# Moving layer 1's modulation out of the first expert loop, and gathering the overflow block ahead

## The chip, the cores and the metric

One core of one Trainium2 chip runs the whole program in one launch. The metric is the device time of that core in microseconds (us). The engines are PE (TensorE, matrix products), DVE (VectorE), ACT (ScalarE), POOL (GpSimd) and SP (SyncE, which here only issues DMAs and waits). They run side by side, each through its own list of instructions in order, and wait for each other on semaphores.

## The reference

Two layers, each with a token mixer and a mixture of experts, over 512 tokens of width 1024 in float32. Each sub-layer is modulated by a conditioning vector: six rows of 1024 numbers per layer, made by one matrix-vector product with a matrix of 1024 x 6144.

```python
cond = jax.nn.silu(c)
for i in range(DEPTH):                                  # DEPTH = 2
    mod = cond @ ada_w[i] + ada_b[i]
    sh_m, sc_m, g_m, sh_f, sc_f, g_f = jnp.split(mod[:, None, :], 6, axis=-1)
    hm = rms_norm(x, norm_mix_gain[i]) * (1.0 + sc_m) + sh_m
    y = nsa_mixer(hm, ...) if i == 0 else mlstm_mixer(hm, ...)
    x = x + g_m * y
    hf = rms_norm(x, norm_ffn_gain[i]) * (1.0 + sc_f) + sh_f
    x = x + g_f * moe_ffn(hf, router_w, router_b, moe_w_gate[i], moe_w_up[i], moe_w_down[i])
```

Each token goes to 2 of 32 experts; an expert has three matrices (gate, up, down) of 512 x 1024 float32 numbers, 2 MB each.

## The kernel before

**Modulation.** The 6144 columns are worked in 16 blocks of 384. For a block, SP loads 1.5 MB of weights and 1.5 KB of bias (`ada_load`, lines 295 to 301). DVE makes eight multiply-adds, one for each slice of the conditioning vector, each fed by the one before (`ada_products`, L1283). PE sums the result over the partitions by a matmul with a matrix of ones into PSUM bank 7 (`ada_sum`, L547), and ACT copies the sum into `mods`, the tile of 6144 modulation numbers. Layer 0's 16 blocks are made at the start of the program, from two buffers in turn: `ada_buf` ("a") and the first 3072 columns of `arena` ("b"). `arena` otherwise holds the rotated queries of the attention (`qT`) and later the tables of the router. Layer 1's 16 blocks are made inside layer 0's expert loop, one for each pair of experts, through `ada_buf` alone.

**Stages.** Layer 0: projections, attention, output projection (`out_project`, L717: four tiles of 128 tokens, two halves each; DVE's `residual` takes each half out of PSUM and PE reuses a bank two tiles later), the norm (`norm`, scaled by DVE at L1315, shifted by POOL at L462, transposed by PE), routing, and the experts. Layer 1: the norm, the mLSTM projections (24 jobs of one 512-column PSUM bank: 8 for q and k at L828, then the gates, then 8 for v and 8 for o at L845), the mLSTM, the output projection, the norm, routing, the experts.

**Routing.** PE makes the logits, ACT takes the sigmoid and copies a gate row, DVE chooses experts; `place` on PE (L726, L730) counts the tokens, DVE places them into slots (64 a block), and POOL gathers the first blocks.

**Experts.** 32 blocks of 64 token slots, one for each expert, and up to 15 overflow blocks for experts with more tokens. `expert_load` on SP brings the three matrices into one of two slots: gate and up when the gate and up matmuls of the expert that held the slot are done, down when its down matmuls are done. POOL gathers a block's tokens from DRAM into `xb` and stores the results of earlier blocks into `z`, with two buffers for each. PE transposes the block (L747), makes the gate and up products (L759), transposes the hidden block (L769) and makes the down product (L780); DVE and ACT make the activation, and DVE takes the result (`take_y`, L1615). After block 31 the program reads how many overflow blocks there are (two in layer 0 and one in layer 1 in this profile) and loops over them. In that loop POOL waits for the store of block 30, then gathers an overflow block, stores it, waits for that store, and gathers the next. `combine` reads `z` back.

Order around the change: SP's list is one queue, so an issue that waits holds all later issues. In layer 0's loop SP issues, for each pair, one modulation block and then the two experts. DVE's products stand between `hidden` and `take_y`, PE's sum between two expert steps.

Of the kernel before, what the change touches and what calls it, by code (L numbers as in the profile page):

```python
# [21 lines left out]
ALU = mybir.AluOpType  # L22
ACT = mybir.ActivationFunctionType
AX = mybir.AxisListType.X

P = 128
# [30 lines left out]
ADA_FIRST = 6  # L57
assert ADA_BLOCKS * ADA_W == ADA_COLS
# [80 lines left out]
def build_trunk(nc, x, c, ada_w, ada_b, norm_mix_gain, norm_ffn_gain,  # L139
# [12 lines left out]
    with ExitStack() as ctx:  # L152
# [35 lines left out]

        ident = cs[:, C_ID:C_ID + P]
# [3 lines left out]
        gain_tile = [hT[:, 0:D]] + 3 * [ada_buf[:, :, :].rearrange("p k n -> p (k n)")[:, 0:D]]  # L193
# [100 lines left out]
        def _(sp):  # L294
# [14 lines left out]
            def expert_load(l, e_expr, u, before=None, y_before=None):  # L309
# [8 lines left out]
                sp.dma_start(parts[0], gate_rows[:, row, :, :]).then_inc(sem(f"wg_{l}_{u}"), 16)  # L318
                sp.dma_start(parts[1], up_rows[:, row, :, :]).then_inc(sem(f"wu_{l}_{u}"), 16)
                if y_before is not None:  # L320
                    sp.wait_ge(sem(f"y_{l}"), y_before)
                sp.dma_start(parts[2], down_rows[:, row, :, :]).then_inc(sem(f"wd_{l}_{u}"), 16)

            def moe_loads(l):

                sp.wait_ge(sem("w_out_used"), NT * (l + 1))
# [11 lines left out]
                if l == 0:  # L338

                    sp.wait_ge(sem("ffn_gate"), 1)  # L340
                with sp.Fori(1, EXPERTS // 2) as i:
                    if l == 0:
                        ada_load(1, ada_buf[:, :, :], i - 1, "next", i - 1)
                    for u in range(2):
                        expert_load(l, i * 2 + u, u, i * 2 + (u - 1), i * 2 + (u - 1))
                if l == 0:
                    ada_load(1, ada_buf[:, :, :], ADA_BLOCKS - 1, "next", ADA_BLOCKS - 1)

                    sp.wait_ge(sem("ada_read_next"), ADA_BLOCKS + GRANT)
                    sp.dma_start(gain_tile[2], norm_mix_gain[1:2, :].to_broadcast([P, D])).then_inc(sem("norm_gain"), 16)  # L350
# [13 lines left out]
                sp.wait_ge(sem(f"y_{l}"), n_ov + EXPERTS)  # L364
# [38 lines left out]
            sp.wait_ge(sem("ada_read_a"), ADA_BLOCKS // 2 + GRANT)  # L403
            sp.dma_start(gain_tile[1], norm_ffn_gain[0:1, :].to_broadcast([P, D])).then_inc(sem("norm_gain"), 16)

# [4 lines left out]
            sp.dma_start(w_out[0], nsa_w_out[0].rearrange("(k p) n -> p k n", p=P)).then_inc(sem("w_out_loaded"), 16)  # L410
# [34 lines left out]
        def _(pool):  # L445
# [44 lines left out]
            def moe_pool(l):  # L490
# [10 lines left out]
                for b in range(EXPERTS - 4, EXPERTS):  # L501
                    store(l, b, b % 2)
# [1326 lines left out]
```

## Time and profile before

| | |
|---|---|
| Median of the three runs | 2114.28 us (2107.14 to 2114.74) |
| The profiled execution | 2109.92 us, its span 2107.9 us |
| PE busy | 1602.1 us, 76% of the span |
| DVE busy | 631.2 us, 30% |
| ACT busy | 348.5 us, 17% |
| POOL busy | 227.0 us, 11% |
| HBM read | 536.46 MB |
| Chain that ended last | PE 51%, DMA 32%, DVE 9% |

The page gives the busy time of each engine, the span in 40 slices and the chain of work that ended last. The shares are averages over stages of different kinds, so the stages have to be read one by one.

### The profile page before, as it was taken

The numbers are of one execution on the slowest core, as the hardware profiler recorded it, in microseconds if no ns is written. First come the engines' busy times: TensorE is split into PE (matmuls) and PEld (weight loads), VectorE is DVE, ScalarE is ACT, GpSimd is POOL, SyncE is SP. The second block draws the span as 40 slices with busy tenths as digits, with TensorE's granted clock in tenths as the row PEclk, the third lists the DMA queues.
The fourth block names the chain that finished last, engine by engine and source line by source line (L and its number), as shares of the span: only waits on it lengthen the run. The fifth ranks groups of instructions, "written<-read, shape, count | busy, mean of one in ns | idle before, by whom it ended". The sixth has DMA issues, their size and how long they took to land.

```text
span 2107.9 us, 18745 instructions
## 1 busy us (share of the span) xinstructions
PE 1602.1 (76%) x6611; PEld 758.6 (36%) x6611; DVE 631.2 (30%) x1295; ACT 348.5 (17%) x862; POOL 227.0 (11%) x301
## 2 busy tenths in 40 slices
PE   1797799994878676778765499989677787778772
PEld 0454556643323232323321254454532333323330
DVE  5676589724221212121220400133420000100112
ACT  0213367611000000000000111141100000000000
POOL 1100000001111111111110200100111111111100
PEclk9998679995989888888887699999678899999996
DMA  9642200008899999999985600020659999999985
GB/s 337 212 147 80 80 1 2 2 1 315 316 411 394 416 388 396 414 401 416 391 334 240 250 1 0 11 80 1 250 216 417 399 390 418 400 391 409 411 333 229
DMA packets 124068, 542.65 MB, mean 257 GB/s; under 512 B 20251, under 2 KB 57404, under 8 KB 72565
## 3 DMA queue, kind: packets, MB, share of 16 engines
q1 hardware_dynamic: 113300, 525.21, 62.9%
q0 software_dynamic: 10720, 16.82, 2.2%
q8 instruction: 28, 0.46, 0.1%
q14 instruction: 20, 0.16, 0.0%
HBM read 536.46 MB, written 23.86 MB: 266 GB/s over the span
## 4 chain that ended last, share of the span: by engine, by line
PE 51%; DMA 32%; DVE 9%; SPq 4%; issue 2%; ACT 1%; POOL 1%; POOLq 0%; DVEq 0%; ACTq 0%
DMA area<-in_moe_w_up 25%; PE ps L759 16%; PE ps L780 6%; PE ps L845 5%; PE ps L717 5%; PE ps L590 3%; PE ps L828 3%; DVE ada_acc L1283 2%; DMA ada_bias<-in_ada_b 2%; PE ps L675 2%; PE ps L688 2%; PE ps L704 2%; SPq L318 1%; DMA hn<-hf,slot_cur 1%; SPq L301 1%
## 5 line engine op out<-in xcount | busy, mean ns | idle before, releaser
L759 PE MATMUL ps<-area,hT 128*64 128x512 f32 x2144 | 558.3, 680 | 168.5 <-DMA area<-in_moe_w_up 166.4
L759 PEld LDWEIGHTS ps<-area,hT 128*64 128x64 f32 x2144 | 190.8, 156 | 493.2 <-issue 486.5
L1606 DVE TENSOR_TENSOR hT<-hT,ps 128x256 f32<-128x256 f32 x67 | 28.2, 421 | 845.5 <-ACT hT L1130 845.5
L780 PE MATMUL ps<-area,hT 128*64 128x512 f32 x1072 | 245.6, 598 | 2.1 <-issue 1.6
L780 PEld LDWEIGHTS ps<-area,hT 128*64 128x64 f32 x1072 | 88.2, 138 | 145.1 <-issue 145.1
L1130 ACT ACTIVATE hT<-ps 128x256 f32<-128x256 f32 x67 | 25.8, 385 | 687.0 <-PE ps L759 687.0
L547 PE MATMUL ps<-ada_acc,ones 128*128 128x384 f32 x64 | 41.6, 744 | 113.2 <-DVE ada_acc L1283 113.2
L845 PE MATMUL ps<-area,hT 128*128 128x512 f32 x256 | 111.8, 599 | 0.0
L717 PE MATMUL ps<-area,hT 128*128 128x512 f32 x256 | 110.4, 593 | 1.2 <-ACT hT L1217 0.8
L484 POOL COPY row_cur<-slot_row 128x1 int32 (+1 forms) x67 | 13.1, 196 | 889.4 <-DVE hn L1615 889.4
L590 PE MATMUL ps<-area,hT 128*128 128x512 f32 (+1 forms) x256 | 105.6, 570 | 3.3 <-ACT hn L1024 2.2
L1283 DVE SCALAR_TENSOR_TENSOR ada_acc<-ada_buf,cond,ada_acc 128x384 f32<-128x384 f32 x168 | 104.0, 619 | 5.9
L747 PE MATMUL ps<-cs,hn 128*128 128x128 f32 x268 | 52.1, 326 | 55.9 <-DMA hn<-hf,slot_cur 54.3
L1615 DVE TENSOR_TENSOR hn<-ps,arena 128x512 f32<-128x512 f32 x67 | 46.4, 692 | 127.8 <-PE ps L780 124.0
L462 POOL TENSOR_TENSOR hn<-hn,mods 128x1024 f32<-128x1024 f32 x16 | 39.5, 2467 | 405.6 <-DVE hn L1315 405.6
L477 POOL DMA_INDIRECT hn<-hf,slot_cur x67 | 70.4, 1051 | 53.2 <-POOL slot_cur L471 53.2
L487 POOL DMA_INDIRECT z<-hn,row_cur x67 | 68.7, 1025 | 56.5 <-POOL row_cur L484 51.7
L845 PEld LDWEIGHTS ps<-area,hT 128*128 128x128 f32 x256 | 49.2, 193 | 61.2 <-issue 61.2
L565 PE MATMUL ps<-cs,hn 128*128 128x128 f32 x128 | 29.0, 406 | 55.0 <-POOL hn L462 42.3
L717 PEld LDWEIGHTS ps<-area,hT 128*128 128x128 f32 x256 | 48.5, 190 | 61.9 <-issue 60.3
L590 PEld LDWEIGHTS ps<-area,hT 128*128 128x128 f32 x256 | 50.1, 197 | 55.4 <-issue 46.5
L747 PEld LDWEIGHTS ps<-cs,hn 128*128 128x128 f32 x268 | 43.5, 214 | 69.0 <-issue 53.0
(261 smaller groups left out, 1564.1 us busy)
## 6 DMA issues: line engine op xcount, KB each, us to landing
area<-in_moe_w_gate SPq DMA_DIRECT2D x67, 2048.0 KB, 14.9
area<-in_moe_w_up SPq DMA_DIRECT2D x67, 2048.0 KB, 19.1
area<-in_moe_w_down SPq DMA_DIRECT2D x67, 2048.0 KB, 10.7
ada_buf<-in_ada_w SPq DMA_DIRECT2D x24, 1536.0 KB
arena<-in_ada_w SPq DMA_DIRECT2D x8, 1536.0 KB
area<-in_mlstm_w_in SPq DMA_DIRECT2D x3, 4096.0 KB, 15.3
area<-in_nsa_w_in SPq DMA_DIRECT2D x8, 920.0 KB, 14.3
area<-in_nsa_cmp_w SPq DMA_DIRECT2D x2, 2048.0 KB, 11.2
```

The source lines that it names most:

```text
L477: pool.indirect_dma_start(xb[u], None, hf_dram[l].rearrange("s (g d) -> (s g) d", g=2), bass.IndirectOffsetOnAxis(ap=slot_cur[:, u:u + 1], ...
L487: pool.indirect_dma_start(z_dram[l].rearrange("s (g d) -> (s g) d", g=2), bass.IndirectOffsetOnAxis(ap=row_cur[:, u:u + 1], axis=0), zb[u] ...
L590: ins = pe.matmul(ps[:, g, 0:cols.stop - cols.start], hTk[:, k, t * P:(t + 1) * P], w_in0[:, k, cols], start=(k == 0), stop=(k == KD - 1))
L675: ins = pe.matmul(ps[:, 2 * (n % 2) + r, 0:(t + 1) * P], qT[rows, pr, t * P:(t + 1) * P], ktz[rows, b, pr // 4, r, 0:(t + 1) * P], start=T ...
L717: ins = pe.matmul(ps[:, 2 * (t % 2) + half, :], hTk[:, k, t * P:(t + 1) * P], w_out[l][:, k, half * 512:(half + 1) * 512], start=(k == 0), ...
L747: ins = pe.transpose(ps[:, 2, r * P:(r + 1) * P], rows[:, r, :], ident)
L759: ins = pe.matmul(ps[64 * h:64 * h + 64, 0, :].rearrange("p (m n) -> p m n", m=2), xbT[u if x is None else x][:, k % 4, k // 4, :], w_gu(u ...
L780: ins = pe.matmul(ps[64 * half:64 * half + 64, 4, :], hidT[:, k % 2, k // 2, :], w_dn(u)[:, k, half * 512:(half + 1) * 512], start=(k == 0 ...
L828: ins = pe.matmul(o, w[:, k, r * P:(r + 1) * P], hTk[:, k, :], start=(k == 0), stop=(k == KD - 1))
L845: ins = pe.matmul(o, hTk[:, k, t * P:(t + 1) * P], w[:, k, half * 512:(half + 1) * 512], start=(k == 0), stop=(k == KD - 1))
L1283: ins = dve.scalar_tensor_tensor(out=ada_acc[:, u, :], in0=buf[:, k, :], scalar=cond[:, KD + k:KD + k + 1], in1=src, op0=ALU.mult, op1=ALU ...
L1615: dve.tensor_tensor(zb[u], ps[:, 4, :], ffn_gate, ALU.mult).then_inc(sem(f"zb_{l}"), 1)
```

## The change

Layer 1's modulation leaves the expert loop of layer 0. Blocks 0 to 5 are multiplied on DVE during layer 0's output projection (three ahead of the first residual, then one ahead of each), from both buffers; PE sums them and ACT copies them at the start of `moe(0)`. Products of a block go straight into its columns of `mods` and the sum replaces them there, except block 5, whose columns still hold a gate in use. Blocks 6 to 15 are loaded through `ada_buf` and multiplied while PE makes the mLSTM projections; PE sums one after each of ten jobs. The gain tile of the second norm moves to the last 1024 columns of `arena`, and its load waits for the end of the scores.

In the overflow part, POOL gathers the first overflow block before the last four stores, and each further one before the store of the block ahead of it. It no longer waits for each store: DVE waits for the last use of its buffer instead. The down matrix of an overflow expert waits on a count of its own (`ov_y`), which SP starts once 31 down products are done. Gate and up loads share one semaphore, and some other semaphores are merged.

```diff
 (SP)
+            for i in range(NEXT_FIRST):
+                if i == 1:
+                    sp.wait_ge(sem("scores"), NT * HEADS)
+                    sp.dma_start(gain_tile[1], norm_ffn_gain[0:1, :]...).then_inc(sem("norm_gain"), 16)
+                if i % 2:
+                    ada_load(1, arena[:, 0:KD * ADA_W]..., i, "b", (ADA_BLOCKS + i) // 2)
+                else:
+                    ada_load(1, ada_buf[:, :, :], i, "a", (ADA_BLOCKS + i) // 2)
...
             def moe_loads(l):
-                sp.wait_ge(sem("w_out_used"), NT * (l + 1))
+                sp.wait_ge(sem("y_taken"), 2 * NT * (l + 1))
...
                 with sp.Fori(1, EXPERTS // 2) as i:
-                    if l == 0:
-                        ada_load(1, ada_buf[:, :, :], i - 1, "next", i - 1)
                     for u in range(2):
                         expert_load(l, i * 2 + u, u, i * 2 + (u - 1), i * 2 + (u - 1))
-                if l == 0:
-                    ada_load(1, ada_buf[:, :, :], ADA_BLOCKS - 1, "next", ADA_BLOCKS - 1)
...
                 sp.wait_ge(sem(f"gu_{l}"), EXPERTS - 1)
+                sp.wait_ge(sem(f"y_{l}"), EXPERTS - 1)
+                sp.sem_inc(sem(f"ov_y_{l}"), GRANT)
                 with sp.If(n_ov > 0), sp.Fori(0, n_ov) as j:
                     sp.wait_ge(sem(f"ov_hid_tr_{l}"), j + GRANT)
-                    expert_load(l, e, 0, None, j + EXPERTS)
+                    expert_load(l, e, 0, None, j + GRANT, "ov_y")
...
-            sp.wait_ge(sem("hn_ready"), 3 * NT)
+            sp.wait_ge(sem("hn_scaled"), 2 * NT + 1)
+            for i in range(NEXT_FIRST, ADA_BLOCKS):
+                ada_load(1, ada_buf[:, :, :], i, "a", (ADA_BLOCKS + NEXT_FIRST) // 2 + i - NEXT_FIRST)
 (POOL)
+                gather(l, EXPERTS, 0, EXPERTS - 1)
+                gather_go(l, 0, EXPERTS // 2 + 1)
                 for b in range(EXPERTS - 4, EXPERTS):
                     store(l, b, b % 2)
-                pool.wait_ge(sem(f"z_stored_{l}_0"), 16 * (EXPERTS // 2))
-                pool.sem_inc(sem(f"ov_stored_{l}"), GRANT)
                 with pool.If(n_ov > 0), pool.Fori(0, n_ov) as j:
-                    gather(l, j + EXPERTS, 0, j + EXPERTS)
-                    gather_go(l, 0, j + EXPERTS // 2 + 1)
-                    store(l, j + EXPERTS, 0, stored=f"z_stored_{l}_ov")
-                    pool.wait_ge(sem(f"z_stored_{l}_ov"), j * 16 + 16)
-                    pool.sem_inc(sem(f"ov_stored_{l}"), 1)
+                    gather(l, j + EXPERTS + 1, 0, j + EXPERTS + 1)
+                    gather_go(l, 0, j + EXPERTS // 2 + 2)
+                    store(l, j + EXPERTS, 0)
 (PE)
+            def next_sum(i):
+                pe.wait_ge(sem("ada_acc"), ADA_BLOCKS + i + 1)
+                pe.wait_ge(sem("ada_mods"), ADA_BLOCKS + i + GRANT)
+                pe.matmul(ps[:, 7, 0:ADA_W], ones[:, :], next_part(i), ...).then_inc(sem("ada_summed"), 1)
             def moe(l):
+                if l == 0:
+                    for i in range(NEXT_FIRST):
+                        next_sum(i)
                 place(l)
...
-                    if l == 0:
-                        ada_sum(0, i + ADA_BLOCKS)
...
                             ins.then_inc(sem("proj1_ready"), 1)
+                            if NEXT_JOB + NEXT_FIRST <= 8 + 8 * part + 2 * t + half < NEXT_JOB + ADA_BLOCKS:
+                                next_sum(8 + 8 * part + 2 * t + half - NEXT_JOB)
 (ACT)
+            def next_take(i):
+                act.wait_ge(sem("ada_summed"), ADA_BLOCKS + i + 1 + GRANT)
+                act.activation(mods[:, i * ADA_W:(i + 1) * ADA_W], ps[:, 7, 0:ADA_W], ACT.Copy)...
 (DVE)
+            def residual_0(t):
+                for i in range(3) if t == 0 else range(t + 2, t + 3):
+                    next_block(i)
+                residual(0, t)
...
             norm(2, lambda t: combine(0, t))
+            for i in range(NEXT_FIRST, ADA_BLOCKS - 5):
+                next_block(i)
             mlstm_gates()
+            for i in range(ADA_BLOCKS - 5, ADA_BLOCKS):
+                next_block(i)
             mlstm_rows()
```

## Rows read from the trace of the kernel before

**Rows 1.** Windows by stage: us, busy by engine (instructions), clock, DMA share, GB/s.

```profile
415.95:471.20 55.25, 55.20 (x128) 24.24 (x128) 12.60 (x18) 5.62 (x10) 4.69 (x2) 1.00 0.00 0
526.30:1098.30 572.00, 433.64 (x1753) 169.00 (x1752) 127.43 (x223) 50.78 (x111) 73.85 (x121) 0.85 0.97 388
...
1200.70:1379.30 178.60, 178.47 (x456) 83.82 (x456) 5.72 (x10) 18.33 (x30) 7.16 (x4) 0.97 0.04 14
...
1546.70:2054.10 507.40, 404.20 (x1721) 159.59 (x1720) 48.38 (x95) 43.13 (x95) 73.88 (x121) 0.91 0.96 388
```

**Rows 2.** Chain of waits, tail of layer 0's experts: start us, us, what.

```profile
1074.78 12.11 DMA ada_bias<-in_ada_b
...
1092.16 1.54 PE ps L547 x2
...
1102.15 6.79 DMA hn<-hf,slot_cur
...
1110.87 9.74 PE ps L759 x32
...
1138.96 6.01 DMA hn<-hf,slot_cur
...
1146.90 8.80 PE ps L759 x32
```

**Rows 3.** Timeline, layer 0's projections: start us, us, engine, line, instructions [idle before].

```profile
82.42 0.81 PE L547 MATMUL ps<-ada_acc,ones 128*128 128x384 f32 x2
...
83.06 7.03 PE L590 MATMUL ps<-area,hT 128*128 128x512 f32 x16
...
83.27 0.49 ACT L993 ACTIVATE mods<-ps 128x384 f32<-128x384 f32 x1
...
96.21 0.55 SPq L300 DMA_DIRECT2D ada_buf<-in_ada_w  x1
...
103.83 0.62 DVE L1283 SCALAR_TENSOR_TENSOR ada_acc<-ada_buf,cond,ada_bias 128x384 f32<-128x384 f32 x1 [2.43 <-DMA ada_bias<-in_ada_b]
```

**Rows 4.** Timeline, last quarter of layer 0's output projection, DVE's residual halves.

```profile
464.33 0.70 DVE L1470 TENSOR_TENSOR ps<-ps,mods 128x512 f32<-128x512 f32 x1 [3.64 <-PE ps L717]
...
471.27 0.70 DVE L1470 TENSOR_TENSOR ps<-ps,mods 128x512 f32<-128x512 f32 x1 [5.52 <-PE ps L717]
```

**Rows 5.** Timeline, the norm after layer 0's experts, DVE beside POOL.

```profile
1177.19 1.28 DVE L1481 SCALAR_TENSOR_TENSOR xs<-hn,small,xs 128x1024 f32<-128x1024 f32 x1
...
1179.96 3.31 POOL L462 TENSOR_TENSOR hn<-hn,mods 128x1024 f32<-128x1024 f32 x1 [14.32 <-DVE hn L1315]
1181.10 3.24 DVE L1481 SCALAR_TENSOR_TENSOR xs<-area,small,xs 128x1024 f32<-128x1024 f32 x1
```

**Rows 6.** Timeline, layer 0's routing: ACT's gate rows and PE's placement.

```profile
490.41 1.26 ACT L1120 ACTIVATE arena<-mods 64x512 f32<-64x512 f32 x2
...
496.83 0.90 PE L726 MATMUL ps<-arena,cs 128*128 128x160 f32 x2 [6.63 <-DVE arena L1537]
```

**Rows 7.** Chain of waits, first gather of layer 0 and of layer 1.

```profile
517.51 5.81 DMA hn<-hf,slot_cur
...
1540.64 3.07 DMA hn<-hf,slot_cur
```

**Rows 8.** Timeline, overflow blocks: issue of the up matrix, gate matmuls.

```profile
1123.26 0.41 SPq L319 DMA_DIRECT2D area<-in_moe_w_up  x1
...
2051.92 0.76 SPq L319 DMA_DIRECT2D area<-in_moe_w_up  x1
...
2069.19 6.28 PE L759 MATMUL ps<-area,hT 128*64 128x512 f32 x22 [0.69 <-ACT hT L1125]
```

**Rows 9.** DMA issues of 2048 to 2095 us: count, size, median us to landing.

```profile
area<-in_moe_w_up SPq DMA_DIRECT2D x1, 2048.0 KB, 13.1
```

**Rows 10.** Timeline, layer 1: load of the v weights, DVE's first gate instruction.

```profile
1190.24 0.38 SPq L424 DMA_DIRECT2D area<-in_mlstm_w_in  x1
...
1266.84 0.19 DVE L1645 TENSOR_TENSOR gates<-ps,gates 128x32 f32<-128x32 f32 x1 [66.39 <-PE ps L835]
```

More of the change, by code:

```diff
@@ L57 @@
 ADA_FIRST = 6
+NEXT_FIRST = 6
+NEXT_JOB = 3
 assert ADA_BLOCKS * ADA_W == ADA_COLS
@@ L478, in gather_go, with store @@
                                         bounds_check=last_row, oob_is_err=False).then_inc(sem(f"xb_{l}_{u}"), 16)
-            def store(l, b_expr, u, stored=None):
+            def store(l, b_expr, u):
                 pool.wait_ge(sem(f"zb_{l}"), b_expr + 1 + GRANT)
@@ L547, in ada_sum @@
                 pe.matmul(ps[:, 7, 0:ADA_W], ones[:, :], ada_acc[:, u, :], start=True, stop=True).then_inc(sem("ada_summed"), 1)
+            def next_sum(i):
+                pe.wait_ge(sem("ada_acc"), ADA_BLOCKS + i + 1)
+                pe.wait_ge(sem("ada_mods"), ADA_BLOCKS + i + GRANT)
+                pe.matmul(ps[:, 7, 0:ADA_W], ones[:, :], next_part(i), start=True, stop=True).then_inc(sem("ada_summed"), 1)
             def norm_transposes(n):
@@ L754, in gate_up @@
                 pe.wait_ge(sem(f"hid_{l}"), b)
[L755 to L756 removed]
+                pe.wait_ge(sem(f"wgu_{l}_{u}"), nth * 32 + 32)
                 for k in range(KD):
@@ L770, in hid_transposes, with down @@
                 ins.then_inc(sem(f"{done}_{l}"), 1)
-            def down(l, u, nth, b):
+            def down(l, u, nth, b, done="y"):
                 pe.wait_ge(sem(f"wd_{l}_{u}"), nth * 16 + 16)
@@ L814, in moe @@
                     hid_transposes(l, j + EXPERTS, "ov_hid_tr")
-                    down(l, 0, j + EXPERTS // 2, j + EXPERTS)
+                    down(l, 0, j + EXPERTS // 2, j + EXPERTS, "ov_y")
             def mlstm_project():
@@ L1121, in moe @@
                 ins.then_inc(sem("ffn_gate"), 1)
+                if l == 0:
+                    for i in range(NEXT_FIRST):
+                        next_take(i)
                 def take_x(b, u):
@@ L1261, in _ @@
                 mlstm_take(job)
+                if NEXT_JOB + NEXT_FIRST <= job < NEXT_JOB + ADA_BLOCKS:
+                    next_take(job - NEXT_JOB)
             mlstm()
@@ L1608, in hidden, with take_y @@
                     dve.tensor_tensor(hid, hid, ps[:, 0, 256:512], ALU.mult).then_inc(sem(f"hid_{l}"), 1)
-                def take_y(b, u, nth):
-                    dve.wait_ge(sem(f"y_{l}"), b + 1)
+                def take_y(b, u, nth, done="y", y=None):
+                    dve.wait_ge(sem(f"{done}_{l}"), b + 1 if y is None else y)
                     if nth is not None:
@@ L1619, in pair @@
                         hidden(i * 2 + 1 + u)
-                        if l == 0 and u == 0:
-                            ada_block("next", ada_buf, 0, i, i + ADA_BLOCKS, i + ADA_BLOCKS)
                         take_y(i * 2 + u, u, nth)
@@ L1734, in ada_pairs @@
                     ada_block("b", arena_buf, 1, i, i * 2 + 1, i * 2)
-            for which in ("a", "b", "next"):
+            for which in ("a", "b"):
                 dve.sem_inc(sem(f"ada_read_{which}"), GRANT)
@@ L1761, in _ @@
             attend()
-            norm(1, lambda t: residual(0, t))
+            norm(1, residual_0)
             routing(0)
```

90 lines of the change are left out of this document (46 added, 44 removed).

## The prediction

> **What bounds the kernel now.** I first cut the span into stages with the table of windows [rows 1], to see what each stage is bound by. The expert loop of layer 0, from the first expert's gate matmul to the end of the last expert's down matmul, takes 572.0 us at a DMA share of 0.97 and 388 GB/s. The same loop of layer 1 takes 507.4 us at 0.96 and 388 GB/s. PE is busy 434 and 404 us in them, so neither is bound by PE: both move bytes at one rate, and layer 0 moves more. 388 GB/s times 572.0 us is 221.9 MB, times 507.4 us 196.9 MB; the 25.0 MB between them are the 16 blocks of layer 1's modulation weights (16 x 1.57 MB), which only layer 0's loop loads. The mLSTM projections are the reverse: 178.6 us with PE busy 178.5 and DMA at 0.04.
>
> Then I read the chain of waits in the tail of layer 0's loop [rows 2]. The last modulation block is loaded behind the last experts (12.11 us), its sum (L547) runs at 1092.16, and only then the last down matmul. After it come the two overflow blocks: a gather of 6.79 us before the first (gate matmuls at 1110.87) and one of 6.01 us before the second (1146.90). The last view is the timeline, for what the moved pieces cost and where they lie.
>
> **The change part by part.** The base is the profiled execution, 2109.92 us (span 2107.9).
>
> 1. *Layer 0's loop loses its 16 loads, products, sums and copies.* Without them the same instructions run in layer 1's loop, so the price is the difference of two rows: 572.0 - 507.4 = 64.6 us saved [rows 1]. The bytes alone give 25.0 MB / 388 GB/s = 64.4 us. At the best rate that I take as an end, 420 GB/s (an estimate above the mean of both loops), it would be 59.5. I take 64.6, with ends 58 and 66.
>
> 2. *Six blocks beside the output projection.* A block is eight DVE instructions of 0.62 us [rows 3], about 5.2 us with the gaps. The projection is 55 us of PE alone, with DMA at 0.00 [rows 1]. DVE works through blocks 0, 1, 2 ahead of the first residual, and one block ahead of each of the other three. Blocks 0 and 1 can be loaded by the time they are wanted; block 2 is loaded after block 0 is read, 7.6 us from issue to use [rows 3]. So the first residual comes at about 429 us, and PE asks for its bank only 27.6 us (half the projection) after its own start at 415.95. In the last quarter DVE idles 3.64 + 5.52 us before its residual halves [rows 4], so block 5 leaves a margin of 4.0 us. I cost this part at nothing; PE's projection hides it. If that cover fails I charge the part of a block that sticks out, up to 3 us.
>
> In this trace DVE and POOL hold each other up: a DVE instruction that overlapped POOL's shift took 3.24 us, the same one before it, without the overlap, 1.28, and the shift 3.31 [rows 5]. The Trainium skill (SBUF — State Buffer, section "SBUF: two separate sides") says that a DVE operation with two SBUF inputs and a GpSimd operation that reads SBUF take turns on one port pair, each holding it for its whole instruction. The block's products have two SBUF inputs and blocks 4 and 5 meet the shifts of tiles 0 and 1, so by that rule the margin of the last quarter falls from 4.0 by up to one shift. By the rule, with the 3.31 us of the row, it would be 0.7 us; the sum stays, and the chance that the cover fails grows.
>
> 3. *Six sums ahead of the placement of tokens.* PE now sums blocks 0 to 5 between the router and `place`, and ACT copies each sum before the next. At present PE waits there 6.63 us for DVE's choice and starts at 496.83 [rows 6]. The first copy can run when ACT has made the gate, 490.41 + 1.26 = 491.67. Each further turn is one sum, 0.81 us in a running stream [rows 3] or 1.54 after an idle time [rows 2], a copy of 0.49 and two hand-overs, 0.15 in all: 1.45 to 2.2 us. Sum 1 starts at 492.3, sum 5 four turns later, ending at 498.9 to 502.6. `place` waits for that, DVE's ranks wait for `place`, POOL's gathers for DVE: the path grows by 2.1 to 5.8 us. PE pauses between sums, which is nearer to the second row, so I take +4.0.
>
> 4. *First gather.* In layer 0 the first gather took 5.81 us, in layer 1 3.07 [rows 7]; layer 0's ran while a modulation block was still queued behind the experts. That load is gone: -2.7 us (0 to -2.7).
>
> 5. *Overflow blocks.* The gather for the first is now sent before the last four stores, for the second during the first, and no store is waited for. What comes last then is the weights. In layer 1 the up matrix was issued at 2051.92 [rows 8] and landed 13.1 us later [rows 9], at 2065.0, while the matmul started at 2069.19 [rows 8]: -4.0 us with a hand-over of 0.15. In layer 0 the first gate matmul began 12.5 us after the down matmul ended at 1098.3; with the spacing of layer 1 (2065.15 - 2054.1 = 11.1) it is -1.5 us. The second overflow block: its up matrix was issued at 1123.26 [rows 8], so the matmul could start at 1123.26 + 13.1 + 0.15 = 1136.5, and it started at 1146.90 [rows 2]: -10.4. Together -15.9 us, with ends 0 (something else late, say the down matrix or the stores) and -17.
>
> 6. *Ten sums in the mLSTM projections.* Each lies in PE's stream, where the projection is PE-bound. In the same pattern (a projection stream with a sum in it) the next matmul started 83.06 - 82.42 = 0.64 us after the sum [rows 3]: +6.5 us for ten. The other end is 1.54 each, +15. Their blocks are loaded through one buffer, so block and load alternate: 7.6 + 5.2 + 0.2 = 13.0 us a block. The first load is queued behind the 4.2 MB issued at 1190.24 [rows 10], about 10.5 us of DMA, so block 6 is done near 1214, block 10 near 1266, when PE's gates arrive (1266.84 [rows 10]), and block 15 near 1331. PE asks for block 15 after the eleventh 512-column job from there, 1266.8 + 11 x 7.0 + nine sums + transposes = 1351. So 20 us of slack hide loads and products. SP is held by these waits; queued behind are a norm gain, the mLSTM gain (wanted by POOL after the job at 1338) and the output weights (issued only when the projections end), so none is late. The rows of gates on DVE come 1 us later at most, with 50 us to spare.
>
> 7. The merged semaphores and the new place of the gain tile: no cost; the gain is loaded when the scores end, some 4 us ahead of the instruction that reads it, and DVE is then still in the attention.
>
> **Sum:** -64.6 + 0 + 4.0 - 2.7 - 15.9 + 6.5 = -72.7 us; 2109.92 - 72.7 = 2037.2. The profiled execution lies 4.4 us under the median of the runs shown (2114.28), which would give 2041.6; I take 2039.
>
> **Rivals.**
> - *The gather ahead brings nothing*, since down weights or stores are as late: the sum loses 15.9, 2055. Against it: the landing time in layer 1 stands 4 us ahead of the matmul [rows 8, 9]. 0.08.
> - *The loop keeps part of its time*, because the slot cycle (a load waits for the matmul that frees its slot) binds and not the bytes. Half the gain would be 2071. Against it: layer 1's loop has that same cycle and runs at 507.4 [rows 1]. 0.06.
> - *The projections wait for the blocks* (the other sign). One buffer, ten loads in turn: beyond 15 us a block, each further us costs 10. With the 12.11 us of the load among the experts [rows 2] a turn is 17.5 and the price 25 us, 2064. It ends slower than before only when a turn passes 15 + 7.3 = 22.3 us, a load of 17 us, +1 us and more on 2110. Against it: nothing else uses the DMA there [rows 1]. 2064 has 0.03, slower 0.02.
> - *The change doesn't take the loads off the stage*: then the loop stays and the sums come on top, about 2105. The diff moves the loads outright. 0.01.
>
> **How the numbers follow.** The forecast holds 0.80; its own bounds are -64.6 between -58 and -66, the placement 2.1 to 5.8, the sums 6.5 to 15, the overflow, and some 4 us that runs differ: 2028 to 2052. The range is taken to 2056 so that the first rival is in it: 2028 to 2056, which leaves out about 0.15: the other rivals and the edges of the forecast. Beyond 0.5% (10.6 us, about what a measurement of this kernel can tell from no change): faster 0.96, same 0.02, slower 0.02.
>
> **What would show it.** Right: layer 0's loop at 507 to 510 us and 388 GB/s; PE's placement 2 to 6 us after DVE's choice; overflow gate matmuls 0.2 us after the up matrix; the projections 6.5 us longer with no PE wait on DVE. Wrong: PE waiting for a residual in the output projection, DVE waiting over 10 us for each block in the projections, a loop of layer 0 well above layer 1's, or gathers still ending last before the overflow matmuls.

## The result, and the profile after

The changed kernel takes 2020.06 us (median of 4 runs, 2019.47 to 2030.24), the kernel before in the same session 2114.51: a ratio of 0.9587 [0.9554, 0.9620]. The direction was right and the size was not: 2039 was forecast, and 2020.06 lies below the range of 2028 to 2056. The profiled execution took 2019.47 us, its span 2017.4.

The table of windows by stage of the changed kernel, columns as in [rows 1]. The stages are, in order: layer 0's output projection, its router stage (to the last router product), the wait for `place`, from `place` to the first gate matmul, the expert loop, the ways to the first and second overflow block; then the mLSTM projections, layer 1's router stage with two stretches inside it, its expert loop, and its overflow block.

```profile
415.59:470.79 55.20, 55.20 (x128) 24.23 (x128) 41.58 (x59) 5.62 (x10) 5.30 (x2) 1.00 0.37 124
470.79:488.94 18.15, 12.22 (x97) 12.23 (x98) 6.86 (x10) 5.12 (x8) 4.69 (x2) 0.81 0.55 193
488.94:501.63 12.69, 8.61 (x12) 2.95 (x12) 7.12 (x30) 3.87 (x8) 0.00 (x0) 0.55 1.02 428
501.63:528.03 26.40, 8.26 (x36) 7.10 (x34) 13.16 (x46) 1.09 (x2) 3.98 (x6) 0.56 0.56 231
528.03:1031.76 503.73, 401.55 (x1722) 141.01 (x1721) 48.38 (x95) 43.12 (x95) 74.91 (x123) 0.91 0.96 392
1031.76:1042.34 10.58, 0.69 (x6) 0.50 (x5) 0.69 (x1) 0.60 (x1) 2.42 (x4) 0.71 1.01 420
1042.34:1066.21 23.87, 13.98 (x54) 4.78 (x54) 1.53 (x3) 1.36 (x3) 2.45 (x4) 0.79 0.66 262
...
1120.01:1305.34 185.33, 185.33 (x476) 87.53 (x476) 55.24 (x90) 23.17 (x39) 7.16 (x4) 0.97 0.29 98
...
1412.39:1430.67 18.28, 12.53 (x97) 12.42 (x96) 6.87 (x10) 5.12 (x8) 4.69 (x2) 0.81 0.56 199
1414.89:1417.39 2.50, 0.00 (x0) 0.00 (x0) 0.66 (x1) 0.57 (x3) 1.76 (x1) 0.55 0.55 121
1422.39:1430.39 8.00, 8.00 (x75) 8.00 (x75) 1.82 (x3) 2.48 (x3) 2.27 (x1) 1.00 0.62 217
1463.87:1966.53 502.66, 399.55 (x1722) 140.62 (x1721) 48.38 (x95) 43.12 (x95) 74.94 (x123) 0.92 0.96 392
1966.53:1977.40 10.87, 0.68 (x5) 0.49 (x5) 0.69 (x1) 0.60 (x1) 2.42 (x4) 0.73 1.01 421
```

The same table for the kernel before, its stages that [rows 1] do not show. They are, in order: layer 0's router stage, the wait for `place`, from `place` to the first gate matmul, the ways to the two overflow blocks of layer 0; then layer 1's router stage with the same two stretches inside it, and the way to its overflow block.

```profile
471.15:490.21 19.06, 12.37 (x97) 12.26 (x96) 6.87 (x10) 5.12 (x8) 4.70 (x2) 0.82 0.54 182
490.21:496.83 6.62, 0.00 (x0) 0.00 (x0) 5.52 (x23) 1.42 (x3) 0.00 (x0) 0.60 1.01 427
496.83:526.30 29.47, 8.49 (x34) 7.25 (x34) 14.76 (x54) 0.60 (x1) 3.98 (x6) 0.50 0.87 351
...
1098.30:1110.87 12.57, 1.13 (x5) 0.73 (x4) 0.69 (x1) 0.60 (x1) 2.42 (x4) 0.67 1.02 424
1110.87:1146.90 36.03, 16.64 (x54) 5.45 (x55) 1.53 (x3) 1.36 (x3) 2.45 (x4) 0.69 0.67 269
...
1487.00:1513.43 26.43, 20.36 (x96) 20.23 (x96) 6.87 (x10) 5.12 (x8) 4.70 (x2) 0.59 0.68 261
1489.50:1492.00 2.50, 0.00 (x0) 0.00 (x0) 0.77 (x1) 0.57 (x3) 1.66 (x1) 0.94 0.50 105
1497.00:1505.00 8.00, 8.00 (x40) 8.00 (x40) 1.44 (x3) 0.60 (x1) 2.36 (x1) 0.50 0.57 196
2054.07:2069.19 15.12, 1.13 (x5) 0.73 (x4) 0.69 (x1) 0.60 (x1) 2.42 (x4) 0.64 0.99 411
```

Set side by side, the 90.5 us between the two spans (2107.9 and 2017.4) divide as follows:

| Stage | Before, us | After, us | Difference | Forecast |
|---|---|---|---|---|
| Layer 0's expert loop | 572.00 | 503.73 | -68.3 | -64.6 |
| Overflow, layer 0, first and second block | 12.57 + 36.03 | 10.58 + 23.87 | -14.2 | -11.9 |
| Overflow, layer 1 | 15.12 | 10.87 | -4.2 | -4.0 |
| Wait for `place`, layer 0 | 6.62 | 12.69 | +6.1 | +4.0 |
| `place` to first gate matmul (first gather) | 29.47 | 26.40 | -3.1 | -2.7 |
| mLSTM projections | 178.60 | 185.33 | +6.7 | +6.5 |
| Output projection, layer 0 | 55.20 | 55.20 | 0 | 0 |
| **Layer 1's router stage** | 26.43 | 18.28 | **-8.1** | none |
| Layer 1's expert loop | 507.4 | 502.7 | -4.7 | none |
| All else | | | -0.7 | none |

The first seven lines are the terms of the prediction; they come to -77.0 against -72.7. The other 13.5 us lie in stages whose work the change leaves as it was. In layer 1's router stage PE does the same 96 matmuls, but in 20.36 us before and 12.53 after: the two long stretches show it, 40 matmuls in 8.00 us at a granted clock of 0.50, against 75 in 8.00 us at 1.00.

The chain of waits of the changed kernel (start us, us, what): the first gather of layer 0, where [rows 7] had 5.81 us, and the two overflow blocks, where [rows 2] had gathers.

```profile
524.33 2.58 DMA hn<-hf,slot_cur
...
1029.66 12.63 DMA area<-in_moe_w_up
...
1042.34 9.17 PE ps L776 x32
...
1054.12 12.06 DMA area<-in_moe_w_up
```

No gather stands before an overflow block any more. Both begin 0.03 to 0.05 us after their up matrix has landed: 1029.66 + 12.63 = 1042.29, and PE starts at 1042.34; 1054.12 + 12.06 = 1066.18, and PE starts at 1066.21.

The timeline of the changed kernel (columns as in [rows 3]): DVE and POOL in the last quarters of layer 0's output projection, the six sums ahead of `place`, two blocks and one sum in the mLSTM projections.

```profile
433.38 4.54 DVE L1304 SCALAR_TENSOR_TENSOR mods<-arena,cond,mods 128x384 f32<-128x384 f32 x7
...
446.57 2.65 POOL L476 TENSOR_TENSOR hn<-hn,mods 128x1024 f32<-128x1024 f32 x1 [198.00 <-DVE hn L1349]
...
447.05 6.50 DVE L1304 SCALAR_TENSOR_TENSOR mods<-ada_buf,cond,mods 128x384 f32<-128x384 f32 x7
...
470.90 0.70 DVE L1504 TENSOR_TENSOR ps<-ps,mods 128x512 f32<-128x512 f32 x1 [2.04 <-PE ps L735]
...
491.06 1.62 PE L565 MATMUL ps<-mods,ones 128*128 128x384 f32 x2 [1.40 <-ACT mods L1133]
493.35 1.62 PE L565 MATMUL ps<-mods,ones 128*128 128x384 f32 x2 [0.67 <-ACT mods L1133]
...
501.63 0.74 PE L744 MATMUL ps<-arena,cs 128*128 128x160 f32 x2
...
1166.51 0.62 DVE L1304 SCALAR_TENSOR_TENSOR mods<-ada_buf,cond,ada_bias 128x384 f32<-128x384 f32 x1 [7.45 <-DMA ada_bias<-in_ada_b]
...
1179.14 0.62 DVE L1304 SCALAR_TENSOR_TENSOR mods<-ada_buf,cond,ada_bias 128x384 f32<-128x384 f32 x1 [7.43 <-DMA ada_bias<-in_ada_b]
...
1255.18 0.81 PE L565 MATMUL ps<-mods,ones 128*128 128x384 f32 x2
1255.82 6.60 PE L860 MATMUL ps<-area,hT 128*128 128x512 f32 x15
```

A turn of the sums is 493.35 - 491.06 = 2.29 us: a sum of 1.62 at the half clock, a copy of 0.49 and the hand-overs. In the projections a block comes every 1179.14 - 1166.51 = 12.63 us, and a sum costs PE 1255.82 - 1255.18 = 0.64 us.

### The profile page after: what moved, and what is told of

Its sections match the earlier page's. It is cut to its first block, busy times and chain, and to the rows that moved or that the text cites. A ratio compares the mean times of both kernels' runs of the same rounds, so it can differ in the third digit from the quotient of the medians.

```text
span 2017.4 us, 18488 instructions
## 1 busy us (share of the span) xinstructions
PE 1570.0 (78%) x6611; PEld 708.7 (35%) x6611; DVE 635.3 (31%) x1295; ACT 348.6 (17%) x862; POOL 229.6 (11%) x305
## 4 chain that ended last, share of the span: by engine, by line
PE 51%; DMA 34%; DVE 9%; SPq 2%; issue 2%; ACT 2%; POOL 1%; PEldq 0%; DVEq 0%; PEld 0%; POOLq 0%; ACTq 0%
DMA area<-in_moe_w_up 30%; PE ps L776 15%; PE ps L797 6%; PE ps L860 6%; PE ps L735 5%; PE ps L608 3%; PE ps L843 3%; PE ps L693 2%; PE ps L706 2%; PE ps L722 2%; DVE ada_acc L1304 2%; DMA ada_bias<-in_ada_b 2%; PE ps L912 1%; DVE hn L1349 1%; PE ps L641 1%
## 5 line engine op out<-in xcount | busy, mean ns | idle before, releaser
L776 PE MATMUL ps<-area,hT 128*64 128x512 f32 x2144 | 551.5, 674 | 229.3 <-DMA area<-in_moe_w_up 229.3
L776 PEld LDWEIGHTS ps<-area,hT 128*64 128x64 f32 x2144 | 166.5, 154 | 568.2 <-issue 333.2
L797 PE MATMUL ps<-area,hT 128*64 128x512 f32 x1072 | 241.6, 592 | 2.6 <-issue 1.6
L1154 ACT ACTIVATE hT<-ps 128x256 f32<-128x256 f32 x67 | 25.8, 385 | 741.7 <-PE ps L776 741.7
L797 PEld LDWEIGHTS ps<-area,hT 128*64 128x64 f32 x1072 | 77.5, 137 | 152.8 <-issue 152.8
L501 POOL DMA_INDIRECT z<-hn,row_cur x67 | 68.6, 1024 | 55.0 <-POOL row_cur L498 55.0
L583 PE MATMUL ps<-cs,hn 128*128 128x128 f32 x128 | 27.1, 385 | 53.6 <-POOL hn L476 41.9
L1158 ACT ACTIVATE hT<-ps 128x256 f32<-128x256 f32 x67 | 25.7, 384 | 223.3 <-PE ps L786 223.3
L693 PE MATMUL ps<-area,arena 64*128 64x128 f32 (+3 forms) x256 | 57.9, 538 | 4.5 <-ACT area L1120 2.2
L1304 DVE SCALAR_TENSOR_TENSOR mods<-ada_buf,cond,mods 128x384 f32<-128x384 f32 x91 | 58.3, 641 | 3.2
L843 PE MATMUL ps<-hT,area 128*128 128x512 f32 x128 | 57.7, 614 | 1.0 <-DVE hT L1357 1.0
```

The costliest lines, as they stand in the source:

```text
L501: pool.indirect_dma_start(z_dram[l].rearrange("s (g d) -> (s g) d", g=2), bass.IndirectOffsetOnAxis(ap=row_cur[:, u:u + 1], axis=0), zb[u] ...
L693: ins = pe.matmul(ps[:, 2 * (n % 2) + r, 0:(t + 1) * P], qT[rows, pr, t * P:(t + 1) * P], ktz[rows, b, pr // 4, r, 0:(t + 1) * P], start=T ...
L776: ins = pe.matmul(ps[64 * h:64 * h + 64, 0, :].rearrange("p (m n) -> p m n", m=2), xbT[u if x is None else x][:, k % 4, k // 4, :], w_gu(u ...
L797: ins = pe.matmul(ps[64 * half:64 * half + 64, 4, :], hidT[:, k % 2, k // 2, :], w_dn(u)[:, k, half * 512:(half + 1) * 512], start=(k == 0 ...
L843: ins = pe.matmul(o, w[:, k, r * P:(r + 1) * P], hTk[:, k, :], start=(k == 0), stop=(k == KD - 1))
L1304: ins = dve.scalar_tensor_tensor(out=acc, in0=buf[:, k, :], scalar=cond[:, KD + k:KD + k + 1], in1=src, op0=ALU.mult, op1=ALU.add)
```

## The experiments

The questions were which part brings what, why layer 1's router stage became shorter, and whether anything of the change can be had cheaper. Stage times below are from the same table of windows.

**The merged semaphores.** One edit gives the changed kernel its two semaphores back, the other gives the kernel before the merged one. The kernel before also ran once more unedited, for the spread of its stages.

```diff
 # e1_split: the changed kernel with
-                sp.dma_start(parts[1], up_rows[:, row, :, :]).then_inc(sem(f"wgu_{l}_{u}"), 16)
+                sp.dma_start(parts[1], up_rows[:, row, :, :]).then_inc(sem(f"wu_{l}_{u}"), 16)
-                pe.wait_ge(sem(f"wgu_{l}_{u}"), nth * 32 + 32)
+                pe.wait_ge(sem(f"wg_{l}_{u}"), nth * 16 + 16)
+                pe.wait_ge(sem(f"wu_{l}_{u}"), nth * 16 + 16)
 # e2_merge: the reverse, in the kernel before
```

> The kernel before, once more, for a second profile of the two stages that the change does not touch and that were shorter after it: layer 1's expert loop (507.4 us before, 502.6 after) and layer 1's norm, router and routing, from the end of the output projection to the first gate matmuls (59.7 before, 51.5 after). Theory A (an execution's own chance: the granted clock in the router stage, the rate in the loop): both differ by several us from the first profile of the same code, in either direction. Theory B (the change shortens them): 507 and 60 again, within 1 us.

> The kernel after, with gate and up loads on two semaphores again, so that PE waits twice ahead of the gate matmuls. Theory B1 (the merged semaphore shortens both expert loops, about 0.1 us an expert on the path): layer 1's loop is back at 506 to 508 us, the gate matmuls start 0.13 us after the up matrix lands in place of 0.04, and the run is 7 to 9 us longer than the kernel after (2027 to 2029). Theory A (chance): within 2 us of the kernel after, 2020.

> The kernel before, with gate and up loads on one semaphore and nothing else changed. Theory B1: both loops get 4 to 5 us shorter, 2104 to 2107 us beside 2114. Theory A: no difference, 2114 within 3 us.

Measured: the kernel before again 2111.21 us; split in the changed kernel 0.9621 [0.9590, 0.9651], 2024.20 us; merged in the kernel before 0.9993 [0.9976, 1.0011]. The split kernel is 4 us over the changed kernel of the other session, between its two theories, and the two intervals overlap, so it decides nothing alone. The merged one ran beside the kernel before and differs from it by 0.4 us where the theory of a gain asked for 7 to 10: the merging brings nothing that can be measured. The unedited repeat had layer 1's router stage at 26.1 us and its loop at 505.8, which taken alone spoke for a stage that the change shortens; layer 0's loop was 576.0, 4 us over the execution that the forecast was read from.

**The two parts apart, and the whole again.** e4 keeps the moved modulation and takes the overflow part back; e5 is the kernel before with the overflow part alone; e6 is the changed kernel unedited.

```diff
 # e4_mod_only: the changed kernel without, e5_ov_only: the kernel before with, among others
+                gather(l, EXPERTS, 0, EXPERTS - 1)
+                gather_go(l, 0, EXPERTS // 2 + 1)
...
-                    gather(l, j + EXPERTS, 0, j + EXPERTS)
-                    gather_go(l, 0, j + EXPERTS // 2 + 1)
-                    store(l, j + EXPERTS, 0, stored=f"z_stored_{l}_ov")
+                    gather(l, j + EXPERTS + 1, 0, j + EXPERTS + 1)
+                    gather_go(l, 0, j + EXPERTS // 2 + 2)
+                    store(l, j + EXPERTS, 0)
```

> The kernel after, with the overflow blocks as before: only the modulation is moved. By the forecast's terms the overflow part is worth 15.9 us, and by the profile after 18.4 (2.0 and 12.1 in layer 0, 4.2 in layer 1): the run is 16 to 18 us longer than the kernel after, about 2037. Rival, the gather ahead brings nothing: 2020.

> The kernel before with the overflow part of the change alone. The terms add up if it is 16 to 18 us shorter than the kernel before; with the modulation still in the loop, the first overflow matmul of layer 0 starts at 10.6 us after the last down product in place of 12.6, the second 24 after the first in place of 36, layer 1's at 11 in place of 15.

> The kernel after, once more, beside the next three. Theory A (the 18 us that the forecast missed are mostly an execution's chance: the router stage at the half or the full clock, 8 us each, and the rate of the expert loops): 2015 to 2030 from run to run, and at least one stage of the profile differs by over 3 us from the first profile of the same code. Theory C (the change brings them in each execution): within 3 us of 2020 in nearly all runs.

Measured: the modulation alone 0.9693 [0.9660, 0.9727], 2047.42 us; the overflow part alone 0.9881 [0.9849, 0.9912], 2086.42; both 0.9561 [0.9534, 0.9588], 2020.70; before 2112.45. That is -65.0 and -26.0, together -91.0, and -91.8 for both at once. The parts add up, but in part by chance: layer 1's router stage has its short value in all three profiles (18.27, 18.33 and 18.56 us), so the 8 us that it lies under the profiles of the kernel before stand in each part and only once in the whole. The forecast's terms were -56.8 for the modulation and -15.9 for the overflow. e4 lies 26.7 us above e6 where 16 to 18 were expected: its three ways to overflow blocks take 14.47, 32.85 and 14.65 us against e6's 10.88, 24.10 and 11.06, which is 15.9, and the largest other difference is layer 1's loop, 509.73 against 500.68, which is the same in both. The windows of e5, the ways to layer 0's two overflow blocks, layer 1's router stage, and the way to its overflow block:

```profile
1098.78:1108.10 9.32, 0.69 (x6) 0.52 (x5) 0.69 (x1) 0.60 (x1) 2.42 (x4) 0.73 1.02 424
1108.10:1132.76 24.66, 16.15 (x54) 5.57 (x55) 1.53 (x3) 1.36 (x3) 2.45 (x4) 0.78 0.64 253
...
1475.71:1494.04 18.33, 12.60 (x97) 12.49 (x96) 6.87 (x10) 5.11 (x8) 4.68 (x2) 0.81 0.56 197
...
2034.88:2045.89 11.01, 0.68 (x5) 0.52 (x5) 0.69 (x1) 0.60 (x1) 2.42 (x4) 0.66 1.02 421
```

Against the kernel before the overflow rows are -3.3, -11.4 and -4.1. And the router stage is at 18.33 us here too, without any modulation moved: it can be short without the ten sums, and without DVE's or SP's relief in the loop of layer 0.

**What shortens layer 1's router stage.** The first thought was a shift: the clock falls some us after the output projection ends, and where it falls early, it is up again for the transposes. e8 adds the time of the ten sums to the kernel before, e9 adds three more to the changed one, and e13 is the changed kernel once more. The results of the added matmuls are not used.

```diff
 # e8_ten_idle_sums, in the kernel before, behind projection jobs 9 to 18
+                            if 9 <= 8 + 8 * part + 2 * t + half < 19:
+                                pe.matmul(ps[:, 7, 0:ADA_W], ones[:, :], cs[:, 0:ADA_W], start=True, stop=True)
 # e9_three_more, in the changed kernel, behind jobs 19 to 21
+                            if 19 <= 8 + 8 * part + 2 * t + half < 22:
+                                pe.wait_ge(sem("ada_mods"), 2 * ADA_BLOCKS + GRANT)
+                                pe.matmul(ps[:, 7, 0:ADA_W], ones[:, :], cs[:, 0:ADA_W], start=True, stop=True)
```

> The kernel before with ten extra 128x384 matmuls on TensorE behind projection jobs 9 to 18, whose results nobody reads: the sums' time on TensorE without any modulation moved. Question: why did layer 1's router stage (end of the out projection to the last router product) go from 26.4 to 18.3 us. Theory A (the shift alone): the clock's fall is tied to where the stage lies behind the earlier rise of the clock, so 6.2 us of work on TensorE ahead of it is enough. The stage takes 18 to 19 us, the projections 237 instead of 231, the layer's loop as before: before +6 -8, some 2 us below it (ratio 0.999). Theory B (what the change took out of DVE, the loads or the sums inside layer 1's loop shortened the stage): the stage stays at 26 to 27 us and the run is 6 us above before (ratio 1.003).

> The changed kernel with three more 128x384 matmuls behind projection jobs 19, 20 and 21, results unused: 1.9 us more of TensorE ahead of the out projection of layer 1. Theory A (the place of the stage behind the clock's rise decides): the clock falls at another distance from the out projection's end; it fell 2.7 us behind it in the changed kernel, and in every profile in which it fell 4.2 us or more behind it the stage took 26 to 27 us, below that 18 to 19. A shift of 1.9 us takes it either to about 0.8 us (stage 18 to 19, run +2 us) or to 4.6 us (stage 26 to 27, run +2 +8 = +10 us, ratio to before near 0.961). Theory B (the stage is short because of what the change took out of layer 1): the stage stays 18.3 and the fall at 2.7 us, run +2 us.

> The changed kernel once more, as the measure for the next on the same chip: 2018 to 2023 us, ratio 0.955 to 0.959.

Measured: e8 0.9997 [0.9969, 1.0025]; e9 0.9621 [0.9585, 0.9657], 2035.18 us; e13 0.9609 [0.9578, 0.9639], 2032.34 us. The windows of e8, layer 1's router stage:

```profile
1501.43:1527.63 26.20, 20.37 (x96) 20.24 (x96) 6.86 (x10) 5.12 (x8) 4.69 (x2) 0.59 0.69 263
```

The windows of e9, layer 1's router stage:

```profile
1423.73:1449.94 26.21, 20.36 (x96) 20.23 (x96) 6.86 (x10) 5.12 (x8) 4.70 (x2) 0.58 0.70 264
1426.23:1428.73 2.50, 0.00 (x0) 0.00 (x0) 0.66 (x1) 0.56 (x3) 1.76 (x1) 0.86 0.57 122
```

The windows of e13, the changed kernel unedited, the same stage:

```profile
1417.62:1443.84 26.22, 20.36 (x96) 20.23 (x96) 6.86 (x10) 5.12 (x8) 4.69 (x2) 0.59 0.69 263
1420.12:1422.62 2.50, 0.00 (x0) 0.00 (x0) 0.65 (x1) 0.56 (x3) 1.77 (x1) 0.95 0.56 123
1427.62:1435.62 8.00, 8.00 (x39) 8.00 (x40) 1.23 (x2) 0.60 (x1) 2.36 (x1) 0.50 0.60 206
```

e13 settles half of it: the changed kernel itself has the long stage in this execution, 26.22 us. So the same instructions take 18.3 or 26.2 us, and the change does not settle which. What goes with it is the moment of the clock's fall. In the second stretch (2.5 to 5 us behind the output projection) the clock is 0.55 in the short case, so it had fallen at its start, and 0.86 to 0.95 in the long ones, so it fell near its end; then the rest of the stage runs at 0.50.

Layer 0's router stage, which the forecast also takes as one number, does the same. Read in steps of 1 us, the 24 router stages of the 12 profiles that leave these stages as they are (e7 and the runs below with extra matmuls ahead of them left out) fall in two groups: in 14 the clock fell 2.0 to 3.7 us behind the output projection and the stage took 18.0 to 19.4 us; in 10 it fell after 4.2 to 5.3 us and the stage took 26.1 to 27.3. Four of the ten are in layer 0 (e2, e3, e8, e9).

What sets the moment is not shown. e9 moved the fall as its first branch expected, but e13 did so without any edit, and in e8 the ten sums left the stage at 26.20 us (the median of e8 would rather have fitted a shorter stage). Two rivals stand. The change may make the short course likelier in layer 1: all four profiles with both of the old parts (before, e0, e2, e8) have the long stage, and six of the eight with a part moved the short one. Or it goes with the session: all three of these profiles in the last two sessions (e8, e9, e13) have the long one, whatever the kernel.

**The clock held up, in both kernels.** Six extra 128x512 matmuls, results unused, where PE waits for the router weights, in the changed kernel (e10) and in the kernel before (e12).

```diff
                 if n % 2:
+                    for _ in range(6):
+                        pe.matmul(ps[:, 7, :], ones[:, :], cs[:, 0:512], start=True, stop=True)
                     pe.wait_ge(sem("router_w"), 48 * (l + 1))
```

> The changed kernel with six extra 128x512 matmuls, results unused, in the gap in which TensorE waits ahead of the router stage's transposes, in both layers: TensorE is busier in the gap of 6 us behind the out projection. If idle time of TensorE in that gap is what takes the clock down, the clock stays at 1.00 through the transposes, and the two stages take 14 to 17 us instead of 18 to 19: 4 to 8 us less than the changed kernel (ratio to before 0.953 to 0.955). If the clock falls by another rule, the stages stay at 18 to 19 or go to 26, and the fillers cost up to 2 us each where they end behind the awaited router weights: 0 to 16 us more.

> The kernel before with the six extra 128x512 matmuls, results unused, in TensorE's gap ahead of the router stage's transposes in both layers, as in the changed kernel with fillers. Theory A (8 us of the surprise is the half clock in layer 1's router stage, which has nothing to do with what the change takes off): the stage takes 17 us instead of 26.4 in layer 1 and 17 instead of 19 (or 27, in the executions in which layer 0 falls late) in layer 0: 9 to 15 us below before, ratio 0.993 to 0.996, and the changed kernel with fillers stands to this one at 2021 / 2100 = 0.962. Theory B (the stage is long in layer 1 of the kernel before for a reason of its own work): the stage stays at 26 us, ratio 0.999 to 1.000.

Measured: e10 0.9558 [0.9532, 0.9584], 2020.91 us; e12 0.9965 [0.9942, 0.9987], 2102.69. The windows of e10, the router stage and expert loop of layer 0, the router stage of layer 1:

```profile
470.23:487.15 16.92, 16.09 (x110) 12.66 (x109) 6.86 (x10) 5.12 (x8) 4.70 (x2) 1.00 0.56 196
526.40:1034.77 508.37, 403.63 (x1722) 141.01 (x1721) 48.36 (x95) 43.11 (x95) 74.75 (x123) 0.90 0.95 388
...
1414.95:1432.33 17.38, 16.43 (x109) 12.87 (x107) 6.86 (x10) 5.12 (x8) 4.71 (x2) 0.98 0.57 199
```

The windows of e12, the same three stages:

```profile
472.85:490.51 17.66, 16.07 (x109) 12.53 (x107) 6.87 (x10) 5.12 (x8) 4.70 (x2) 1.00 0.56 186
526.81:1100.07 573.26, 435.08 (x1753) 169.72 (x1752) 127.32 (x223) 50.51 (x111) 73.64 (x121) 0.85 0.97 388
...
1488.07:1505.95 17.88, 16.70 (x108) 13.13 (x107) 6.87 (x10) 5.12 (x8) 4.70 (x2) 0.96 0.57 197
```

The fillers hold the clock at 0.96 to 1.00 through the stage, which takes 17 to 18 us in both layers of both kernels. The kernel before gains 8.3 us by that, just under the 9 to 15 expected. The changed kernel gains nothing beyond its spread over the three sessions, where 4 to 8 us were expected. With the clock held in both, the spans are 2103.9 and 2024.2. The prediction's own terms, taken from these two, are -64.9 (loop), -14.6 (overflow), +6.0 (`place`), -3.0 (first gather) and +3.0 (projections, taken up to the output projection), together -73.5, where -72.7 was forecast. That closeness is partly luck: e12's projections took 182.41 us at a clock of 0.95, where those of the kernel before took 178.47 at 0.97, so that the ten sums look 3.9 us cheaper here, and e12's second overflow block came 3.7 us sooner. The other 6.2 us of the 79.7 between the spans are small differences spread over untouched stages, 2.6 of them ahead of layer 0's output projection.

**Can the six sums and the router stage be had cheaper?** e3 moves the sums behind the first part of `place`. e7 loads the router weights earlier and lets only the first router product wait for them. e11, and e14 again, are e3 with the fillers.

```diff
 # e3_sums_later, the changed kernel: behind the first count of `place` instead of ahead of `place`
+                if l == 0:
+                    for i in range(NEXT_FIRST):
+                        next_sum(i)
...
 # e7_router, the changed kernel, ahead of the router weights' loads and of the first router product
-                sp.wait_ge(sem("y_taken"), 2 * NT * (l + 1))
+                sp.wait_ge(sem("y_taken"), 2 * NT * l + 1)
...
-                    pe.wait_ge(sem("router_w"), 48 * (l + 1))
...
+                            if t == 1:
+                                pe.wait_ge(sem("router_w"), 48 * (l + 1))
```

> The kernel after, with the six sums of layer 0's routing moved behind the first part of the placement, where PE waits 12 us for DVE. The theory that they stand on the path by 6 us (PE's placement started at 501.6, 12.7 us after the last router product, in place of 6.6): the run is 5 to 6 us shorter, 2014 to 2015. Rival, the sums were hidden by the load of the first experts, which the first gate matmuls would wait for anyway: no change, 2020.

> The kernel after, with the router's weights loaded after the first residual half in place of the last, and the wait for them moved from the norm's transposes to the first router product. If PE's 6 us of waiting ahead of the transposes is what lets its clock fall in the router stage, then that stage (18 or 26 us from the end of the output projection to the last router product) is 12 us in both layers and never 20 or more: 12 us shorter than the kernel after at its best, 2008, and up to 28 shorter at its worst. Rival, the clock falls all the same and only the wait goes: 6 us in each layer, 26 becomes 20.

> The changed kernel with its six sums of layer 0 moved behind the first part of the one-hot places (which took the wait there from 12.7 to 6.6 us, while the router stage ahead of it lost 8 us to the half clock in that profile) and with the six fillers of 128x512 in the gap ahead of the transposes in both layers. If the fillers hold the clock up, the 6 us come through: 2020 -6 -(4 to 8) = 2006 to 2010 us, ratio to before 0.950 to 0.952. If they don't, 2015 to 2025 us, as without them.

> The six sums of layer 0 behind the first part of the places, and the fillers, once more. If the 6.1 us of the places and the 1 to 2 us of each router stage come through, it is 6 to 10 us below the changed kernel of the same call, ratio to before 0.951 to 0.953. If what was seen was spread, the two are within 3 us.

Measured: e3 0.9591 [0.9561, 0.9622], 2022.71 us; e7 0.9588 [0.9550, 0.9626], 2025.43; e11 0.9532 [0.9507, 0.9558], 2014.86; e14 0.9558 [0.9532, 0.9584], 2016.31. The windows of e3, layer 0's router stage, the wait for `place`, and from there to the first gate matmul:

```profile
472.34:498.91 26.57, 20.36 (x97) 20.23 (x96) 6.86 (x10) 5.12 (x8) 4.70 (x2) 0.58 0.69 261
498.91:505.55 6.64, 0.01 (x2) 0.00 (x1) 5.53 (x23) 1.42 (x3) 0.00 (x0) 0.50 1.01 424
505.55:532.64 27.09, 17.53 (x47) 10.31 (x47) 14.73 (x54) 3.54 (x7) 4.04 (x6) 0.50 0.48 195
```

The windows of e7, layer 0's router stage, and below them the same stage of e14:

```profile
469.80:489.34 19.54, 17.61 (x98) 17.20 (x96) 8.29 (x10) 4.89 (x8) 4.70 (x2) 0.64 0.71 268
```

```profile
471.75:489.00 17.25, 16.08 (x108) 12.54 (x107) 6.87 (x10) 5.11 (x8) 4.70 (x2) 1.00 0.56 191
```

In e3 the wait for `place` is back at 6.64 us, 6 us less, at +0.7 behind it. But the router stage ahead of it ran at the half clock in that execution, and those 8 us hid the gain in the profile; its six runs, 2010.64 to 2029.93 us, decide nothing either. In e7 the first transposes run at once and PE is busy for 17.61 of the 19.54 us, yet the clock fell (0.64 over the stage), and the stage is longer than the changed kernel's 18.15. So the clock can fall without that wait, as the rival had it.

With the fillers the gain comes through: the wait is 6.63 us in the profiles of e11 and e14, where e10 has 12.58. e11 was 6.1 us below e10 in one session, though 2014.86 is above the 2006 to 2010 expected. e14 was 16.0 below the unedited changed kernel in another, where 6 to 10 were expected and the latter mostly ran at 2032 us. Their intervals overlap, so the medians of single sessions don't decide it; in both the version is the fastest of those that ran, and it is well below the kernel before.

## Why the prediction was wrong, point by point

- **The step that failed is the sum's closing bound**, "some 4 us that runs differ". The sum gives every stage that the change doesn't touch a difference of nothing, and takes the base from one execution. Between the two profiles these stages differ by 13.5 us: 8.1 in layer 1's router stage, which takes 18.3 or 26.2 us with the same instructions (26.43 in the execution of before, 18.28 in that of after), and 4.7 in layer 1's loop. The terms themselves were 4.3 us short together. With the long stage (e13) the changed kernel's span was 2035.2, just what the forecast gives (2107.9 - 72.7), in part by chance, as the loops spread too. The forecast's range should have carried 8 us to the fast side for that stage.
- **Layer 0's loop** (-64.6): the mechanism holds, at 388 GB/s before and 392 after, and the gain was 68.3 us. The size was read as the difference of two rows of one execution. The kernels with before's loop had 570.9 to 576.0 us, mean 573.8 of six; those with the new loop 501.9 to 508.4, mean 505.4 of eleven. That is -68.4, so the term was some 4 us short, and its end of -66 was too near.
- **Layer 1's loop**, unchanged, ran at 500.7 to 511.4 us in these kernels, means 506.7 before (six) and 506.0 after (eleven). The -4.7 of the two profiles is spread and no effect.
- **Overflow** (-15.9): it brought -18.4, beyond the end of -17. The reason holds: the up weights come last, and PE starts 0.03 to 0.05 us after them. The second block of layer 0 was mis-sized, -12.2 for -10.4, since the up matrix landed in 12.06 us, not 13.1, and was issued sooner behind the first block. Executions with the old overflow part also differ there, 32.4 to 36.2 us.
- **Six sums ahead of `place`** (+4.0, ends 2.1 and 5.8): they cost +6.1, just above the upper end. A turn took 2.29 us where 2.2 was the most, since each sum ran at the half clock, 1.62 us against the 1.54 of [rows 2].
- **First gather** (-2.7): -3.1, and 2.58 us for the gather. The reason holds, with a condition that the prediction did not see: in e2 and e8, with the old loads but layer 0's router stage at 27.1 and 27.3 us, the stage from `place` took 26.7 and 26.8 us already, and the gather 2.68 and 2.76. There the gather ran about 10 us later, and nothing was left for the change to gain.
- **Ten sums** (+6.5): +6.7, each 0.64 us. The size is right for these two profiles; the projections without sums took 178.5 to 178.9 us in three profiles and 182.4 to 182.5 in two others (e5, e12).
- **Six blocks beside the output projection** (nothing): the cover held, 55.20 us before and after. A block's seven products took 6.50 us beside POOL's shift (2.65) and 4.54 without, so DVE's last idle time shrank by 1.96, from the margin of 4.0 to 2.04. The Trainium skill (SBUF — State Buffer, section "SBUF: two separate sides"), cited in the prediction for taking turns on a shared port, fits in kind; the loss was less than the whole shift.
- **Ten blocks in the projections**: a turn took 12.6 us for 13.0, and PE was busy for all of the 185.33 us. The rival in which PE waits for them fell, and so did the others.

Still open: why the clock falls at the one or the other moment, and 8 to 12 us of the medians. With the clock held the change is worth 82 us by the medians of two sessions (2102.69 and 2020.91) and 86 by their ratios to the kernel before (0.9965 and 0.9558), against 73.5 from the terms of the two profiles; the spread of the loops hides what the rest is.

## What to carry to other kernels

Before summing a change, compare the untouched stages across executions: a stage that runs from an idle gap into small matmuls can differ by 8 us with the same instructions, and a base taken from one profile has one of its values built in. Price a loop's gain by the mean of several executions where the loop spreads by 5 us or more. And sums of 1.6 us at the half clock ahead of a waiting chain are better placed behind its first step: with the clock held up, that edit took the wait from 12.58 to 6.63 us, and it is the 6 us between the medians of e10 and e11, as far as one session tells.

## What was unexpected of the hardware

PE can be busy without a pause and stay at the half clock: 20.36 us of transposes and router products at 0.50 (1.2 GHz), where the same 96 matmuls took 12.5 us when the clock had risen to 1.00 (2.4 GHz) among them. The same program took either course in different executions. The Trainium skill (TensorE: Matmul & The Clock Gate, section "What's actually happening") says that the chip's watch over TensorE's activity runs free of the kernel's start, so that the moment of a change differs from run to run. The moments seen here, 2.0 to 5.3 us behind the output projection in the same stages, agree with that in kind; no run here shows that this is their cause. Six matmuls in the gap ahead of the stage, of no use otherwise, kept it at 0.96 to 1.00 in every profile that had them.
